# Second attention of two blocks: each logit product of normed queries and keys as three rounded products of halves

## The chip, the cores and the metric

One core of a Trainium2 chip runs the whole program: two transformer blocks on one sequence of 1024 positions with 1024 features. The metric is the device time of one execution in microseconds. The engines are TensorE (PE; its weight loads are listed as PEld), VectorE (DVE), ScalarE (ACT), GpSimd (POOL) and SyncE (SP), which here issues DMAs. Each runs its own instruction list in order and waits for others on counting semaphores.

## The reference

The first block (differential attention, a gated linear recurrence, a convolutional gated feed-forward) is not touched. In the second block the change touches the stick-breaking attention alone: 8 heads of 64 features, queries and keys RMS-normed per head, logits z = q k / 8, and weights from sigmoids and a running product over the keys, back from the query's own position.

```
q = rms_norm(q.reshape(b, s, 8, 64), q_norm_g)        # the same for k
z = einsum('bqhd,bkhd->bhqk', qi, kj) * 64 ** -0.5
log_beta, log_rem = log_sigmoid(z), where(causal, log_sigmoid(-z), 0)
suffix = cumsum(log_rem, reverse) - log_rem
weights = where(causal, exp(log_beta + suffix), 0)
o = einsum('bhqk,bkhd->bqhd', weights, vj)
```

## The kernel before

Activations lie feature-major: 128 features on the partitions, 1024 positions along the free axis. A large product of float32 is made of three rounded products (type fp32r): an operand is split into its rounded value, `hi`, and the remainder, `lo`, and `hi*hi + hi*lo + lo*hi` are added in PSUM. A step of such a product (`k_step`) is three matmuls of 128x128 weights and 512 columns.

The second attention handles the 8 heads in four pairs, called heads p = 0 to 3 here and in the code: the two of a pair lie on partitions 0 to 63 and 64 to 127 (`hh` = 0, 1). `sk[p % 2]` holds queries and keys of pair p in float32, `sv` the values. A pair is walked in 12 segments (`SEGS`, `NSEG` = 12): query blocks j = 0 to 7 of 128 rows; each has a masked segment of 128, 256, 384 or 512 keys, and from j = 4 on a second one of 512 keys. In order the widths are 128, 256, 384, 512, 128, 512, 256, 512, 384, 512, 512, 512.

Software pipeline over segments n. TensorE (the loop over `range(NSEG + 2)`): `logits(p, n + 1)`, `values(p, n - 2)`, then for both `hh` `turn(p, n - 1, hh)` (transposes of the weights) and a few steps of fill: the projections of the next pair (units `U_SB + 3 (p + 1)` on: queries, keys, values; in head 3 units for the short convolution) in numbers given by `sb_slots`: 3 steps in each of the first eight slots of heads 0 to 2, 1 in each of the last eight, and some 1.85 throughout in head 3. ScalarE: two sigmoids a segment (`betas`), copies of the turned weights (`turned_weights`) and of outputs (`out_rows`). VectorE: the scan (`remains`), the masked product (`weights`), and in between the evictions of the fill (`evict`). GpSimd splits the fill's weights: when a half unit of TensorE ends, it makes `w_hi` and then `w_lo` of a later unit (L886, L891), each pass over 128x1024.

`logits` (L1528) makes for each `hh` one float32 matmul of 64 rows, 128 query columns and up to 512 keys, into two PSUM banks of its own.

The norm: sums of squares by TensorE (`head_sums`), root and reciprocal (`head_sqrt`, `head_factor`). In head 0 TensorE broadcasts the factors into PSUM banks (`head_bcast`), and VectorE multiplies queries and keys in two passes of 1024 columns (L2425), each counted in `qk2_ready`; TensorE waits for both, makes the first two logits, turns the values, and does the fill of slots 0 and 1. For pair p + 1 the factors are ready in segment 7 of pair p, and SP sends them through memory into `spread_qk` with one DMA out (L847) and four broadcasts in (L853). VectorE waits for all four (`qk_fac_in`) after segment 10 and makes the same two passes (L2450); TensorE waits for them before the first two logits of the next pair, which it issues when it has turned segment 11.

Of the kernel before, what the change touches and what calls it, by code (L numbers as in the profile page):

```python
# [26 lines left out]
P = 128  # L27
T = 1024
# [280 lines left out]
def bass_two_blocks(nc, io):  # L309
    ctx = ExitStack()  # L310
    with ctx:
# [117 lines left out]
        spread_qk = at("spread_qk", (2, T), -15 * KB)  # L429
        past = at("past", T, TMP)  # L430
# [202 lines left out]
        qk2_ready = sem("qk2_ready")  # L633
        g_sq = sem("g_sq")
# [11 lines left out]
        def _(sp_):  # L646
# [197 lines left out]
            def spread_qk_factors(p):  # L844
# [4 lines left out]
                sp_.wait_ge(qk2_ready, 2 * p)  # L849
# [157 lines left out]
        def _(pe):  # L1007
# [519 lines left out]
            def logits(p, n):  # L1527

                j, k0, w, _ = SEGS[n]
                s = NSEG * p + n  # L1530
                for hh in range(2):
                    if s >= 2:
                        pe.wait_ge(sa_done, 2 * (s - 2) + hh + 1)
                    r = slice(64 * hh, 64 * hh + 64)
                    mm(ps[:, 2 + 2 * (s % 2) + hh, 0:w], sk[p % 2][r, 0, j * P:(j + 1) * P],  # L1535
                       sk[p % 2][r, 1, k0:k0 + w], start=True, stop=True).then_inc(z_mm, 1)
# [41 lines left out]
            pe.wait_ge(qk2_ready, 2)  # L1578
            logits(0, 0)
            logits(0, 1)  # L1580
            for p in range(HEADS):
# [3 lines left out]
                for n in range(NSEG + 2):  # L1585
# [6 lines left out]
                    if n == 0:  # L1592
# [6 lines left out]
                        if p == 0:  # L1599
                            norm_fill(p, slots[0])  # L1600
                        norm_fill(p, slots[1])
                        continue
                    for hh in range(2):
                        if n <= NSEG:
                            turn(p, n - 1, hh)
                        if n == NSEG and hh and more:
                            pe.wait_ge(qk2_ready, 2 * p + 4)
# [75 lines left out]
        def _(dve):  # L1683
# [705 lines left out]

            def remains(p, n, hh):  # L2390
# [33 lines left out]
            for t, gain in enumerate((dcol("qn"), col("kn"))):  # L2424
                stt(sk[0][:, t, :], sk[0][:, t, :], gain, banks(4 - 2 * t), ALU.mult, ALU.mult).then_inc(qk2_ready, 1)  # L2425
            leave_half(U_SB + 2, 1, sv[:, :])
            dve.wait_ge(x_out, 16 * KT)
            for p in range(HEADS):
# [6 lines left out]
                for n in range(NSEG + 1):  # L2435
# [11 lines left out]
                    if p + 1 < HEADS and n == NSEG - 2:  # L2447
                        dve.wait_ge(qk_fac_in, 64 * (p + 1))
                        for t, gain in enumerate((dcol("qn"), col("kn"))):
                            stt(sk[(p + 1) % 2][:, t, :], sk[(p + 1) % 2][:, t, :], gain, spread_qk[:, t, :],  # L2450
                                ALU.mult, ALU.mult).then_inc(qk2_ready, 1)
# [87 lines left out]
        def _(act):  # L2539
# [522 lines left out]

            def square(p, t):
# [5 lines left out]
            for p in range(HEADS):  # L3069
                if p == 0:  # L3070
# [5 lines left out]
                    act.wait_ge(x_out, 16 * KT)  # L3076
                for n in range(NSEG + 2):
# [11 lines left out]
                    if n < NSEG:  # L3089
                        betas(p, n, 0, False)  # L3090
                        betas(p, n, 1, False)
# [187 lines left out]
```

## Time and profile before

| | us |
|---|---|
| median of 3 runs (lowest, highest) | 2808.99 (2807.75, 2810.55) |
| the profiled execution | 2807.14 |
| its span, first to last instruction | 2805.0 |
| TensorE busy in it | 2733.7 (97%) |
| VectorE busy | 1903.6 (68%) |
| GpSimd busy | 1187.2 (42%) |
| ScalarE busy | 1008.6 (36%) |

The second attention runs from about 1574 to 1850 us of the span. A row of a timeline gives the start, the time, the engine, the line, the operation, what it writes and reads with partitions and columns, how many instructions were merged, and in brackets the engine's idle time in front and what ended it. The rows of a float32 matmul come in pairs, since each is made in two passes, and matmul records overlap: the time from one start to the next start is what a matmul occupies.

### The profile page before, as it was taken

The numbers are of one execution on the slowest core, as the hardware profiler recorded it, in microseconds if no ns is written. First come the engines' busy times: TensorE is split into PE (matmuls) and PEld (weight loads), VectorE is DVE, ScalarE is ACT, GpSimd is POOL, SyncE is SP. The second block draws the span as 40 slices with busy tenths as digits, with TensorE's granted clock in tenths as the row PEclk, the third lists the DMA queues.
The fourth block names the chain that finished last, engine by engine and source line by source line (L and its number), as shares of the span: only waits on it lengthen the run. The fifth ranks groups of instructions, "written<-read, shape, count | busy, mean of one in ns | idle before, by whom it ended". The sixth has DMA issues, their size and how long they took to land. (4 is left out here: it accounts for less than half of the span.)

```text
span 2805.0 us, 37303 instructions
## 1 busy us (share of the span) xinstructions
PE 2733.7 (97%) x14818; PEld 2202.1 (79%) x14818; DVE 1903.6 (68%) x2244; ACT 1008.6 (36%) x1482; POOL 1187.2 (42%) x705
## 2 busy tenths in 40 slices
PE   8999999999899999999999999999999999999999
PEld 6888877777678888888888666678778888888887
DVE  7777577776877777667769677855855545554555
ACT  5455533332422222222353355523332232232251
POOL 3111100002467766667665321133464555555553
PEclk9999999999999999999999999999999999999999
DMA  3111011121111111111212111112111111111112
GB/s 124 33 42 42 25 51 39 39 98 35 38 52 57 53 57 49 50 53 57 68 59 88 43 39 39 39 45 105 42 49 53 57 49 50 56 49 54 56 61 75
DMA packets 66118, 152.17 MB, mean 54 GB/s; under 512 B 8120, under 2 KB 12064, under 8 KB 65952
## 3 DMA queue, kind: packets, MB, share of 16 engines
q1 hardware_dynamic: 61632, 135.78, 15.4%
q10 hardware_dynamic: 4320, 14.09, 1.3%
q8 instruction: 115, 1.88, 0.3%
q14 instruction: 51, 0.42, 0.0%
HBM read 138.92 MB, written 8.56 MB: 53 GB/s over the span
## 5 line engine op out<-in xcount | busy, mean ns | idle before, releaser
L1022 PE MATMUL ps<-a_hi,w_hi 128*128 128x512 f32 x1120 | 463.2, 414 | 11.6 <-POOL w_lo L891 10.3
L886 POOL TENSOR_TENSOR w_hi<-w_raw,der 128x1024 fp32r<-128x1024 f32 (+1 forms) x57 | 105.9, 1857 | 864.8 <-PE ps L1024 715.6
L1024 PE MATMUL ps<-a_hi,w_lo 128*128 128x512 f32 x1120 | 439.3, 392 | 0.0
L1023 PE MATMUL ps<-a_lo,w_hi 128*128 128x512 f32 x1120 | 438.3, 391 | 0.0
L933 POOL TENSOR_TENSOR w_lo<-w_raw,w_hi 128x512 fp32r<-128x512 f32 x214 | 324.4, 1518 | 268.5 <-ACT w_hi L2541 268.4
L2209 DVE TENSOR_TENSOR x<-ps,x 128x512 f32<-128x512 f32 x432 | 295.3, 689 | 149.5 <-PE ps L1197 146.3
L2541 ACT ACTIVATE w_hi<-w_raw 128x512 fp32r<-128x512 f32 (+1 forms) x251 | 170.2, 680 | 540.2 <-PE ps L1197 238.5
L1022 PEld LDWEIGHTS ps<-a_hi,w_hi 128*128 128x128 f32 x1120 | 211.7, 189 | 57.5 <-issue 17.3
L1024 PEld LDWEIGHTS ps<-a_hi,w_lo 128*128 128x128 f32 x1120 | 210.8, 188 | 46.4
L933 POOL TENSOR_TENSOR w_lo<-asum,w_hi 128x512 fp32r<-128x512 f32 x114 | 166.1, 1457 | 184.5 <-ACT w_hi L2541 184.5
L1023 PEld LDWEIGHTS ps<-a_lo,w_hi 128*128 128x128 f32 x1120 | 211.8, 189 | 35.3 <-issue 0.2
L2541 ACT ACTIVATE w_hi<-asum 128x512 fp32r<-128x512 f32 x114 | 72.0, 632 | 384.4 <-PE ps L1197 235.9
L1195 PE MATMUL ps<-fb_hid,w_hi 128*128 128x512 f32 x512 | 199.5, 390 | 1.0 <-DVE x L2209 1.0
L1196 PE MATMUL ps<-fb_hid,w_hi 128*128 128x512 f32 x512 | 199.2, 389 | 0.0
L1197 PE MATMUL ps<-fb_hid,w_lo 128*128 128x512 f32 x512 | 199.2, 389 | 0.0
L891 POOL TENSOR_TENSOR w_lo<-w_raw,w_hi 128x1024 fp32r<-128x1024 f32 (+1 forms) x59 | 154.4, 2617 | 70.9 <-DVE de L1855 63.9
L1154 PE MATMUL ps<-fa_comb,w_hi 128*128 128x512 f32 x352 | 138.6, 394 | 4.2 <-DVE fa_comb L2152 4.1
L1155 PE MATMUL ps<-fa_comb,w_hi 128*128 128x512 f32 x352 | 138.0, 392 | 0.0
L1156 PE MATMUL ps<-fa_comb,w_lo 128*128 128x512 f32 x352 | 137.9, 392 | 0.0
L1195 PE MATMUL ps<-fa_hid,w_hi 128*128 128x512 f32 x352 | 137.3, 390 | 0.2 <-DVE x L2209 0.2
L1197 PE MATMUL ps<-fa_hid,w_lo 128*128 128x512 f32 x352 | 136.9, 389 | 0.0
L1196 PE MATMUL ps<-fa_hid,w_hi 128*128 128x512 f32 x352 | 136.9, 389 | 0.0
(403 smaller groups left out, 6228.4 us busy)
## 6 DMA issues: line engine op xcount, KB each, us to landing
w_raw<-in_w_mix SPq DMA_DIRECT2D x54, 512.0 KB, 3.6
w_raw<-in_w_f SPq DMA_DIRECT2D x96, 256.0 KB, 2.6
w_raw<-in_w_gu SPq DMA_DIRECT2D x88, 256.0 KB, 2.6
w_raw<-in_w_ple SPq DMA_DIRECT2D x16, 512.0 KB, 3.6
chunk<-in_w_f SPq DMA_DIRECT2D x32, 256.0 KB, 3.0
chunk<-in_w_dn SPq DMA_DIRECT2D x22, 256.0 KB, 2.9
w_raw<-in_w_dn SPq DMA_DIRECT2D x22, 256.0 KB, 3.0
x<-in_x SPq DMA_DIRECT2D x8, 512.0 KB, 7.6
```

The costliest lines, as they stand in the source:

```text
L891: nc.gpsimd.tensor_tensor(w_lo[:, s, 0:cols[s]], w_raw[:, s, 0:cols[s]], w_hi[:, s, 0:cols[s]].bitcast(F32), ALU.subtract).then_inc(w_spli ...
L933: nc.gpsimd.tensor_tensor(ring(w_lo, r), src, ring(w_hi, r).bitcast(F32), ALU.subtract).then_inc(e_lo, 1)
L1022: mm(ps[:, bank, :], wh, hi[:, k, cols], start=(k == 0), stop=False)
L1023: mm(ps[:, bank, :], wh, lo[:, k, cols], start=False, stop=False)
L1024: last = mm(ps[:, bank, :], wl, hi[:, k, cols], start=False, stop=(k == nk - 1))
L1154: mm(ps[:, bank, :], wh, hi, start=start, stop=False, skip_group_check=True)
L1155: mm(ps[:, bank, :], wh, lo, start=False, stop=False, skip_group_check=True)
L1195: mm(ps[:, bank, :], wh, hi, start=(k == 0), stop=False)
L1196: mm(ps[:, bank, :], wh, lo, start=False, stop=False)
L1197: last = mm(ps[:, bank, :], wl, hi, start=False, stop=(k == NB - 1))
L2209: tt(x[:, u, c], ps[:, 5 + (2 * KT * (ff.group0 + g) + n) % 3, :], x[:, u, c], ALU.add).then_inc(x_add, 1)
L2541: return nc.scalar.activation(out, in_, f, **kw)
```

## The change

Queries and keys are normed by halves of 512 columns (`normed`, VectorE: four passes a head in place of two of 1024). ScalarE rounds each half into `sk_hi` (`rounded_qk`), VectorE subtracts that from the float32 value and writes the rounded remainder to `sk_lo` (`remainders`). Each logit is then three rounded matmuls of 64 rows in place of one in float32: hi*hi, hi*lo, lo*hi, alternating between the two `hh`. Before segments 0 and 4 TensorE waits for the remainders of the first and the second half (`sk_low`). For pair p + 1 the four steps stand behind segments 9 to 12 of pair p in VectorE's list: norming of half 0, its remainders, norming of half 1, its remainders; the wait for the factors moves from segment 10 to 9. ScalarE's copies stand in segment 10 before the turned weights of `hh` = 1, and in segment 12. In head 0 TensorE does the fill of slot 0 ahead of the first logits.

```
@@ tiles
+        sk_hi = [[at("skq_hi_even", T, -7 * KB, F32R), at("skk_hi_even", T, 148 * KB, F32R)],
+                 [at("skq_hi_odd", T, 152 * KB, F32R), at("skk_hi_odd", T, 156 * KB, F32R)]]
+        sk_lo = [at("sk_lo_even", (2, T), S0, F32R), at("sk_lo_odd", (2, T), 128 * KB, F32R)]
@@ SP, spread_qk_factors
-                sp_.wait_ge(qk2_ready, 2 * p)
+                sp_.wait_ge(qk2_ready, 4 * p)
@@ TensorE, logits
-                for hh in range(2):
-                    if s >= 2:
-                        pe.wait_ge(sa_done, 2 * (s - 2) + hh + 1)
-                    r = slice(64 * hh, 64 * hh + 64)
-                    mm(ps[:, 2 + 2 * (s % 2) + hh, 0:w], sk[p % 2][r, 0, j * P:(j + 1) * P],
-                       sk[p % 2][r, 1, k0:k0 + w], start=True, stop=True).then_inc(z_mm, 1)
+                if n in (0, 4):
+                    pe.wait_ge(sk_low, 4 * p + 2 + n // 2)
+                hi, lo = sk_hi[p % 2], sk_lo[p % 2]
+                rows_, keys = slice(j * P, (j + 1) * P), slice(k0, k0 + w)
+                for part in range(3):
+                    for hh in range(2):
+                        if s >= 2 and part == 0:
+                            pe.wait_ge(sa_done, 2 * (s - 2) + hh + 1)
+                        r = slice(64 * hh, 64 * hh + 64)
+                        q = lo[r, 0, rows_] if part == 2 else hi[0][r, rows_]
+                        kk = lo[r, 1, keys] if part == 1 else hi[1][r, keys]
+                        last = mm(ps[:, 2 + 2 * (s % 2) + hh, 0:w], q, kk, start=(part == 0), stop=(part == 2))
+                        if part == 2:
+                            last.then_inc(z_mm, 1)
@@ TensorE, entry of head 0
-            pe.wait_ge(qk2_ready, 2)
+            norm_fill(0, sb_slots(0)[0])
+            pe.wait_ge(qk2_ready, 4)
             logits(0, 0)
             logits(0, 1)
...
                         transposes(sv, 6, sv_tr)
-                        if p == 0:
-                            norm_fill(p, slots[0])
                         norm_fill(p, slots[1])
...
                         if n == NSEG and hh and more:
-                            pe.wait_ge(qk2_ready, 2 * p + 4)
                             logits(p + 1, 0)
@@ VectorE
+            def normed(p, c, factors):
+                cols = slice(c * HALF, (c + 1) * HALF)
+                for t, gain in enumerate((dcol("qn"), col("kn"))):
+                    stt(sk[p % 2][:, t, cols], sk[p % 2][:, t, cols], gain, factors[t][:, cols],
+                        ALU.mult, ALU.mult).then_inc(qk2_ready, 1)
+            def remainders(p, c):
+                cols = slice(c * HALF, (c + 1) * HALF)
+                for t in range(2):
+                    dve.wait_ge(sk_high, 4 * p + 2 * c + t + 1)
+                    tt(sk_lo[p % 2][:, t, cols], sk[p % 2][:, t, cols], sk_hi[p % 2][t][:, cols].bitcast(F32),
+                       ALU.subtract).then_inc(sk_low, 1)
...
-            for t, gain in enumerate((dcol("qn"), col("kn"))):
-                stt(sk[0][:, t, :], sk[0][:, t, :], gain, banks(4 - 2 * t), ALU.mult, ALU.mult).then_inc(qk2_ready, 1)
+            for c in range(2):
+                normed(0, c, [banks(4), banks(2)])
+            remainders(0, 0)
             leave_half(U_SB + 2, 1, sv[:, :])
+            remainders(0, 1)
...
-                    if p + 1 < HEADS and n == NSEG - 2:
-                        dve.wait_ge(qk_fac_in, 64 * (p + 1))
-                        for t, gain in enumerate((dcol("qn"), col("kn"))):
-                            stt(sk[(p + 1) % 2][:, t, :], sk[(p + 1) % 2][:, t, :], gain, spread_qk[:, t, :],
-                                ALU.mult, ALU.mult).then_inc(qk2_ready, 1)
+                    if p + 1 < HEADS:
+                        if n == NSEG - 3:
+                            dve.wait_ge(qk_fac_in, 64 * (p + 1))
+                            normed(p + 1, 0, [spread_qk[:, t, :] for t in range(2)])
+                        elif n == NSEG - 2:
+                            remainders(p + 1, 0)
+                        elif n == NSEG - 1:
+                            normed(p + 1, 1, [spread_qk[:, t, :] for t in range(2)])
+                        elif n == NSEG:
+                            remainders(p + 1, 1)
@@ ScalarE
+            def rounded_qk(p, c):
+                cols = slice(c * HALF, (c + 1) * HALF)
+                for t in range(2):
+                    act.wait_ge(qk2_ready, 4 * p + 2 * c + t + 1)
+                    av(sk_hi[p % 2][t][:, cols], sk[p % 2][:, t, cols], ACT.Copy).then_inc(sk_high, 1)
...
                     head_sqrt(N_QK)
                     act.wait_ge(x_out, 16 * KT)
+                    rounded_qk(0, 0)
+                    rounded_qk(0, 1)
...
                         betas(p, n, 1, False)
+                    if n == NSEG - 2 and p + 1 < HEADS:
+                        rounded_qk(p + 1, 0)
                     if 1 <= n <= NSEG:
                         turned_weights(p, n - 1, 1)
                     if n >= 2:
                         out_rows(p, n - 2)
                     if p + 1 < HEADS:
+                        if n == NSEG:
+                            rounded_qk(p + 1, 1)
```

## Rows read from the trace of the kernel before

**Rows 1.** Timeline of TensorE: the first logits of head 0.

```profile
1574.25 0.93 PE L1535 MATMUL ps<-sk_even 64*128 64x128 f32 x8 [0.99 <-DVE sk_even L2425]
```

**Rows 2.** Timeline of VectorE, head 0, from the scan of segment 10 on.

```profile
1628.89 2.34 DVE L2400 TENSOR_TENSOR_SCAN srem<-sb,past 128x512 f32<-128x512 f32 x2
1631.97 0.29 DVE L2411 TENSOR_TENSOR sa<-sa,ctri 128x128 f32<-128x128 f32 x1 [0.75 <-ACT sa L2541]
...
1633.84 1.27 DVE L2450 SCALAR_TENSOR_TENSOR sk_odd<-sk_odd,der,spread_qk 128x1024 f32<-128x1024 f32 x1
...
1636.23 2.45 DVE L2400 TENSOR_TENSOR_SCAN srem<-sb,srem,past 128x512 f32<-128x512 f32 x2
```

**Rows 3.** Timeline of TensorE: turn of segment 11, head 0.

```profile
1639.32 0.66 PE L1545 MATMUL ps<-ident,sw 128*128 128x128 f32 x4 [1.41 <-DVE sw L2416]
```

**Rows 4.** Timeline of GpSimd, entry of head 0 and segment 3 of head 1.

```profile
1573.34 1.89 POOL L886 TENSOR_TENSOR w_hi<-w_raw,der 128x1024 fp32r<-128x1024 f32 x1 [18.26 <-PE ps L1024]
1575.31 2.39 POOL L891 TENSOR_TENSOR w_lo<-w_raw,w_hi 128x1024 fp32r<-128x1024 f32 x1
...
1659.62 1.89 POOL L886 TENSOR_TENSOR w_hi<-w_raw,der 128x1024 fp32r<-128x1024 f32 x1 [12.00 <-PE ps L1024]
1661.59 3.20 POOL L891 TENSOR_TENSOR w_lo<-w_raw,w_hi 128x1024 fp32r<-128x1024 f32 x1
```

**Rows 5.** Timeline of VectorE: the two scans of segment 3, head 1.

```profile
1660.18 5.68 DVE L2400 TENSOR_TENSOR_SCAN srem<-sb,past 128x512 f32<-128x512 f32 x2
```

**Rows 6.** Timeline of TensorE: fill steps, logits of 512 and of 128 keys.

```profile
1585.06 0.39 PE L1023 MATMUL ps<-a_lo,w_hi 128*128 128x512 f32 x1
1585.29 0.40 PE L1024 MATMUL ps<-a_hi,w_lo 128*128 128x512 f32 x1
1585.62 1.13 PE L1535 MATMUL ps<-sk_even 64*128 64x512 f32 x4
1586.68 0.44 PE L1559 MATMUL ps<-swt,svt 128*64 128x128 f32 x4
...
1591.80 0.49 PE L1535 MATMUL ps<-sk_even 64*128 64x128 f32 x4
1592.23 0.66 PE L1559 MATMUL ps<-swt,svt 128*64 128x128 f32 x8
```

**Rows 7.** Timeline of TensorE: four float32 products on the whole array.

```profile
45.63 3.67 PE L1336 MATMUL ps<-dq_even,swapm 128*128 128x512 f32 x8 [0.52 <-ACT der L2541]
```

**Rows 8.** Timeline, weight loads of the logits of 512 keys, head 1.

```profile
1654.66 0.30 PEld L1535 LDWEIGHTS ps<-sk_odd 64*128 64x128 f32 x4 [0.35 <-issue]
```

**Rows 9.** Timeline of VectorE: the first norming pass of head 0.

```profile
1571.72 1.28 DVE L2425 SCALAR_TENSOR_TENSOR sk_even<-sk_even,der,ps 128x1024 f32<-128x1024 f32 x1 [2.16 <-PE ps L1104]
```

**Rows 10.** Groups by line and shape, ScalarE: busy us, mean ns, idle in front.

```profile
L2541 ACT ACTIVATE w_hi<-w_raw 128x512 fp32r<-128x512 f32 x222 | 139.6, 631 | 472.7 <-PE ps L1197 238.5 <-PE ps L1156 170.3 <-POOL w_raw L964 21.8
```

**Rows 11.** Groups by line and shape, VectorE: a remainder with rounded result.

```profile
L1958 DVE TENSOR_TENSOR mg_lo<-mix,mg_hi 128x1024 fp32r<-128x1024 f32 x4 | 4.9, 1214 | 0.0
```

**Rows 12.** Timeline of TensorE: two long idle times.

```profile
1556.86 0.58 PE L1136 MATMUL ps<-hsm,ident 64*128 64x128 f32 x2 [3.48 <-DVE hsm L2385]
...
2035.65 0.50 PE L1154 MATMUL ps<-fb_comb,w_hi 128*128 128x512 f32 x1 [2.90 <-DVE fb_comb L2152]
```

**Rows 13.** Windows behind those: busy PE, PEld, DVE, ACT, POOL, then granted clock.

```profile
1556.80:1560.20 3.40, 3.34 (x19) 2.92 (x20) 0.16 (x2) 1.02 (x1) 0.00 (x0) 0.50 0.34 123
...
2035.70:2039.10 3.40, 3.00 (x12) 2.12 (x12) 3.40 (x3) 0.99 (x2) 1.73 (x1) 1.00 0.00 0
```

**Rows 14.** Timeline of SP's queue: the four broadcasts of head 0.

```profile
1622.67 2.65 SPq L853 DMA_DIRECT2D spread_qk<-qk_factors  x4
```

**Rows 15.** Answer on the tile `spread_qk`, of all twelve broadcasts.

```profile
DMA to landing us min/median/max: 3.8/4.7/6.0
```

**Rows 16.** Timeline of VectorE: last eviction of values and first weights, head 3.

```profile
1781.27 0.69 DVE L1710 TENSOR_TENSOR sv<-ps,rstd 128x512 f32<-128x512 f32 x1 [3.31 <-PE ps L1024]
...
1786.21 0.29 DVE L2416 TENSOR_TENSOR sw<-sa,srem 128x128 f32<-128x128 f32 x1
```

More of the change, by code:

```diff
@@ L633, in bass_two_blocks @@
         qk2_ready = sem("qk2_ready")
+        sk_high = sem("sk_high")
+        sk_low = sem("sk_low")
         g_sq = sem("g_sq")
```

## The prediction

> **What bounds the kernel now.** First the slices of the page: TensorE is busy in every slice of the second attention (1574 to 1850 us), so an operation that shortens TensorE's queue there shortens the run, unless TensorE waits next for somebody else. Second the timeline of TensorE around the logits, to price them. Third the idle times of TensorE by releaser: of those the change touches, 0.99 us before the first logits, which wait for VectorE's normed queries [rows 1], and 1.41 us late in each of heads 0 to 2, where VectorE, not TensorE, is behind: it runs scan, weights, two norming passes and the next scan without a pause, and TensorE's turn of segment 11 waits for the weights [rows 2, 3]. So the stage has two regimes: TensorE's in segments 0 to 8 and in all of head 3, VectorE's in segments 9 to 11 of heads 0 to 2. Fourth GpSimd's timeline, since VectorE slows beside it [rows 4, 5].
>
> **TensorE: the logits.** A segment's two float32 products of 512 keys take 1.06 us from their start to the next operation's (1585.62 to 1586.68), of 128 keys 0.43 us (1591.80 to 1592.23) [rows 6]. So 0.22 us are fixed and 1.64 ns go to each key. Eight records of float32 products on the whole array (four products, two passes each) take 3.67 us, 0.9 us a product of 512 columns [rows 7]; so in 1.06 us the two 64-row products run side by side, on the upper and lower rows of the array. A rounded product on the whole array follows its predecessor by 0.23 us at 512 columns [rows 6]. No row shows a rounded product on 64 rows. Upper bound on its price: the two heads' products run one after the other, six of 0.23 us. Lower bound: side by side as the float32 ones, three steps of 0.23 us. I take side by side, the nearest rows being the float32 products in the same place: 0.22 + 3 x 0.228 = 0.90 us at 512 keys, 0.16 less than now; in proportion 0.12 less at 384, 0.08 less at 256. At 128 the three streams are short against their weight loads; between 0.05 saved and 0.1 lost I take 0.05 lost. Segments 0 to 8 of a head hold two of 128, two of 256, two of 384 and three of 512: 0.10 - 0.16 - 0.24 - 0.48 = -0.78 us. Segments 9 to 11 (512 each) give 0.48 us more, but in heads 0 to 2 that falls into VectorE's regime and is worth nothing. Sum: 3 x 0.78 + 1.26 = **3.6 us saved**.
>
> Four weight loads of such a pair are all issued and done within 0.30 us of its 1.05 us [rows 8], so the second load of a row group ran beside that group's first pass. The Trainium skill (TensorE: Matmul & The Clock Gate, Part 3, "What overlaps and what doesn't") says that a load overlaps a matmul in flight only when the row groups differ. By that rule each third product would show one more load, about 0.1 us; this row speaks against it, and the consequence is rival D.
>
> **Entry of head 0.** Before: two norming passes of 1024 columns from 1571.72 us [rows 9], TensorE done with its tile at 1574.25 - 0.99 = 1573.26, logits at 1574.25 [rows 1]. After: four passes of 512, then two subtractions, and only then logits. Two passes of 1024 take 1633.84 to 1636.23, 2.39 us [rows 2]; in halves I take 1.26 us a pair, so norming ends at 1574.2. ScalarE's copies (0.63 us each [rows 10]) run beside the second pair and are done in time. But the subtractions read two SBUF tiles, and GpSimd's first pass on a weight tile begins at 1573.34, when TensorE's tile ends, and lasts 1.89 us, the second 2.39 us from 1575.31 [rows 4]. What such a neighbour does is shown at 1660: two scans, whose pair takes 2.34 us alone [rows 2], take 5.68 us [rows 5] over GpSimd's 1.89 and 3.20 us [rows 4]: the first scan waits out the first pass, GpSimd's second pass gets in between, the second scan waits for that. A subtraction of 1024 columns with a rounded result takes 1.21 us [rows 11], so 0.6 at 512. First subtraction 1575.2 to 1575.85, GpSimd to 1578.2, second to 1578.8. TensorE has nine products of moved-up fill in front (9 x 0.23 = 2.1 us, to 1575.35) and then idles 3.5 us instead of 0.99: **+2.5 us**. Bounds: GpSimd doesn't get in between, and the logits start near 1576.4, +0.1; or as taken. What follows (the first turn) is then due later than VectorE and ScalarE need, so nothing else is late.
>
> An idle time of 3.48 us was followed by 3.4 us at a granted clock of 0.50, that is 1.2 GHz of 2.4; one of 2.90 us was not [rows 12, 13]. At 3.5 us I stand at the first: 3.4 us at half speed lose **1.7 us**; the other end is zero.
>
> **Late in heads 0 to 2.** Before, VectorE after the weights of segment 9: scan 2.34, weights 1.87 (1631.97 to 1633.84, after 0.75 idle), norming 2.39, scan of 11 at 1636.23 [rows 2]. After: norming of one half (1.26) comes a segment earlier, a subtraction pair (2 x 0.6 = 1.2) stands after the weights of 10, the rest after the weights of 11. Sum before the scan of 11: 1.26 + 2.34 + 1.87 + 1.2 = 6.7 us. If nothing waited, that would start it at 1628.89 + 6.7 = 1635.6, 0.6 us early, since the idle 0.75 is filled. But the norming now waits for the broadcast factors a segment earlier. Their four DMAs are issued from 1622.67 for 2.65 us [rows 14], the last at about 1624.7; they land 3.8 to 6.0 us after issue, 4.7 in the median [rows 15]. At 6.0 the last is there at 1630.7, while VectorE is free at 1628.85, and the scan starts at 1637.4, 1.2 us late; at 4.7, 1629.4, it is on time. I take 1.2 once and 0.6 in the two other heads: **+2.4 us**, bounds -1.8 and +3.6. GpSimd rests in this stretch, so no collision. ScalarE's two copies (2 x 0.63 [rows 10]) stand in front of the turned weights of segment 9, for which TensorE's values wait; TensorE then reaches its next wait 1.2 us later, but that wait, for the weights of 11, ends later anyway. Cost zero; without the cover 1.2 us a head (rival E). SP's own wait for the old factors to be read (now for four passes) is met a head earlier; nothing queues behind it.
>
> **Entry of heads 1 to 3.** The last subtractions come after the last values of the next head are evicted, just as GpSimd starts its two passes: again blocked once before and once between. From that eviction to the first weights it takes 1781.27 to 1786.50, 5.2 us, in head 3 now [rows 16]. After: GpSimd's first pass to about 1.95, subtraction 0.6, second pass 2.39, subtraction 0.6, two short scans 0.75, mask and weights 0.6: 6.9 us. Head 3 has three fill steps of three products in front of the first turn, and TensorE waits 1.5 us more. Heads 1 and 2 have six, 2.1 us more, which covers it: zero (bound 0.5 each). **+1.5 us**, other end zero.
>
> **Sum.** -3.6 + 2.5 + 1.7 + 2.4 + 1.5 = +4.5 us. The profiled execution took 2807.14 us (span 2805.0), 1.85 under the median of the runs; the difference goes on the median: 2808.99 + 4.5 = **2813.5 us**.
>
> **Rivals.** A is the forecast, chance 0.55, own range 2808 to 2819. B: the waits don't form (GpSimd does not get between two subtractions, the factors land in the median time or sooner): -3.6 + 0.1 - 0.6 x 3 = -5.3, 2803.7 us. For it: the DMA median; against: [rows 5]. Chance 0.17. C, on the other side: rounded products on 64 rows don't run side by side. Then a segment of 512 keys takes 0.22 + 6 x 0.228 = 1.59 us, 0.53 more than now, of 384 0.40, of 256 0.26, of 128 about 0.2 more; segments 0 to 8 cost 3.3 us more a head, head 3 4.9: 14.8, with the waits (8.1) +22.9, 2831.9 us. It decides from the first logits on; against it stands only that float32 products do run side by side. Chance 0.13. D: the third product of each row group shows its weight load, 0.1 us (a third of the 0.30 of [rows 8], where two and two run together) in the 39 pairs of TensorE's regime: +3.9, 2817.4 us. Against it the same row. Chance 0.05. E: ScalarE's copies delay the turned weights of segment 9 uncovered, 1.2 us in three heads: +3.6, 2817.1 us; for it, ScalarE runs in order; against, VectorE is later still. Chance 0.10.
>
> **The numbers.** Some 0.2%, 5.6 us, is what a measurement of this kernel tells from no change: 2803.4 to 2814.6. A crosses it upwards in four of ten cases, C always, D and E mostly: slower 0.44. B reaches the lower line in a third of its cases: faster 0.06. The rest, 0.50, is no difference. 2804 to 2820 us takes in nine tenths of A, D and E and most of B, and leaves out C.
>
> **What would show it.** Right: pairs of the rounded logits start a few ns apart and a segment of 512 takes 0.90 us to the next operation; TensorE idles some 3.5 us before the first logits, released by a subtraction that ran while GpSimd was at its weights, with a granted clock of 0.5 after it; VectorE idles until the DMA of the factors before the first norming half of heads 1 to 3; turn of segment 11 waits 2 to 3 us; head 3's first turn waits 1.5 us. Wrong: 1.6 us a segment (C), 1.0 us (D), two subtractions back to back beside GpSimd (B), waits for ScalarE's turned weights that no later wait swallows (E).

## The result and the profile after

The changed kernel takes 2812.60 us in the median (2810.02 to 2815.49, 22 runs) against 2808.35 us (2807.17 to 2810.55, 22 runs) for the kernel before on the same chip: a ratio of 1.0015, 95% interval 1.0009 to 1.0021. That is 4.25 us more; the forecast was 4.5 more. It lies inside the 0.2% that the forecast called no difference, and the interval leaves no doubt that it is a loss. The profiled execution of after took 2815.49 us (span 2813.4), the longest of its runs, and is 8.35 us over the profiled execution of before (2807.14). Of these, 2.84 us lie ahead of the attention, in code that the change leaves as it is, 5.3 us in the attention and 0.2 us behind it. So the profile shows 1 us more of loss in the attention than the medians show in all.

To place them, the starts of TensorE's turns are counted here from the start of the first head's factor broadcast (1569.70 us before, 1572.54 after). After minus before:

| point | difference, us | what lies in it |
|---|---|---|
| first turn of head 0 | +4.79 | entry of head 0 |
| turn of segment 8, head 0 | +3.97 | logits of head 0: -0.82 |
| first turn of head 1 | +4.70 | late in head 0: +0.73 |
| turn of segment 8, head 1 | +3.90 | logits: -0.80 |
| first turn of head 2 | +5.12 | late in head 1: +1.22 |
| turn of segment 8, head 2 | +4.31 | logits: -0.81 |
| turn of segment 11, head 2 | +5.25 | late in head 2: +0.94 |
| first turn of head 3 | +6.48 | entry of head 3: +1.23 |
| last values of head 3 | +5.32 | logits of head 3: -1.16 |

The logits' stretches in the table begin at the first turn, so in heads 0 to 2 they hold segments 3 to 10; those of segments 0 to 2 fall into the entries.

The logits come first, as TensorE's timeline of after (start, us, engine, line, operation, output<-inputs, array, shape, count, and in brackets the idle time before and who ended it). Six products of 512 keys and then the next operation, to be held against [rows 6], and below them the weight loads (PEld) of the second and third products:

```profile
1593.24 0.51 PE L1547 MATMUL ps<-skk_hi_even,skq_hi_even 64*128 64x512 f32 x2
1593.58 0.40 PE L1547 MATMUL ps<-sk_lo_even,skq_hi_even 64*128 64x512 f32 x2
1593.81 0.40 PE L1547 MATMUL ps<-skk_hi_even,sk_lo_even 64*128 64x512 f32 x2
1594.14 0.33 PE L1572 MATMUL ps<-swt,svt 128*64 128x128 f32 x2
```

```profile
1593.35 0.19 PEld L1547 LDWEIGHTS ps<-sk_lo_even,skq_hi_even 64*128 64x128 f32 x2
1593.58 0.19 PEld L1547 LDWEIGHTS ps<-skk_hi_even,sk_lo_even 64*128 64x128 f32 x2
```

Two products in each row, one per head, start within one step; the steps follow at 0.34 and 0.23 us, and 0.90 us lie between the first start and the next operation, where [rows 6] have 1.06. The Trainium skill (TensorE: Matmul & The Clock Gate, Part 3, "What overlaps and what doesn't") lets a weight load run beside a product only on other rows of the array. The trace does not agree with it: both heads' loads for the second products run from 1593.35 to 1593.54 us, while both first products, begun at 1593.24, are under way, and the second products begin at 1593.58. The 1.0 us that the prediction estimated for that rule (rival D) is not there.

Measured so, from the first start of a pair to the next operation, 512 keys take 0.17 us less than before, 384 keys 0.13 less, 256 keys 0.03 to 0.08 less and 128 keys 0.06 more. Segments 3 to 10 gain 0.98 us by that; 0.16 of it goes into a longer wait for ScalarE within the turn of segment 7 (1.08 us where before had 0.92), and 0.82 are left.

The entry of head 0: VectorE, then GpSimd, then TensorE, then windows (us, then busy PE, PEld, DVE, ACT, POOL with counts, then the granted clock).

```profile
1574.56 0.75 DVE L2405 SCALAR_TENSOR_TENSOR sk_even<-sk_even,der,ps 128x512 f32<-128x512 f32 x1 [2.16 <-PE ps L1109]
...
1576.54 0.74 DVE L2405 SCALAR_TENSOR_TENSOR sk_even<-sk_even,vec,ps 128x512 f32<-128x512 f32 x1
1577.20 1.41 DVE L2413 TENSOR_TENSOR sk_lo_even<-sk_even,skq_hi_even 128x512 fp32r<-128x512 f32 x1
1578.53 2.82 DVE L2413 TENSOR_TENSOR sk_lo_even<-sk_even,skk_hi_even 128x512 fp32r<-128x512 f32 x1
...
1581.88 0.68 DVE L2413 TENSOR_TENSOR sk_lo_even<-sk_even,skq_hi_even 128x512 fp32r<-128x512 f32 x1
```

```profile
1576.17 1.89 POOL L891 TENSOR_TENSOR w_hi<-w_raw,der 128x1024 fp32r<-128x1024 f32 x1 [18.28 <-PE ps L1029]
1578.14 2.67 POOL L896 TENSOR_TENSOR w_lo<-w_raw,w_hi 128x1024 fp32r<-128x1024 f32 x1
```

```profile
1581.50 0.47 PE L1547 MATMUL ps<-skk_hi_even,skq_hi_even 64*128 64x128 f32 x2 [3.37 <-DVE sk_lo_even L2413]
```

```profile
1578.13:1581.50 3.37, 0.00 (x0) 0.03 (x1) 3.37 (x3) 1.12 (x1) 2.67 (x1) 0.79 0.00 0
1581.50:1586.90 5.40, 5.40 (x25) 4.77 (x26) 2.86 (x8) 2.26 (x7) 0.00 (x0) 0.50 0.29 99
```

A subtraction alone takes 0.68 us (1581.88). The first one here takes 1.41 us and ends, at 1578.61, 0.55 us behind GpSimd's first pass (1576.17 + 1.89 = 1578.06); GpSimd's second pass begins at 1578.14, before VectorE's second subtraction, and that one takes 2.82 us and ends 0.54 us behind this pass. This is the pattern of [rows 4, 5] at another place. TensorE idles 3.37 us, against 0.99 in [rows 1], and the next 5.4 us run at a granted clock of 0.50.

Late in head 0, VectorE (against [rows 2]) with the same norming rows of heads 1 and 2, then TensorE (against [rows 3]), then SP and the broadcasts' landing (against [rows 14, 15]):

```profile
1637.23 0.75 DVE L2405 SCALAR_TENSOR_TENSOR sk_odd<-sk_odd,der,spread_qk 128x512 f32<-128x512 f32 x1 [1.60 <-DMA spread_qk<-qk_factors]
...
1643.86 2.46 DVE L2426 TENSOR_TENSOR_SCAN srem<-sb,srem,past 128x512 f32<-128x512 f32 x2
...
1706.71 0.75 DVE L2405 SCALAR_TENSOR_TENSOR sk_even<-sk_even,der,spread_qk 128x512 f32<-128x512 f32 x1 [2.12 <-DMA spread_qk<-qk_factors]
...
1775.79 0.75 DVE L2405 SCALAR_TENSOR_TENSOR sk_odd<-sk_odd,der,spread_qk 128x512 f32<-128x512 f32 x1 [1.73 <-DMA spread_qk<-qk_factors]
```

```profile
1640.64 1.09 PE L1572 MATMUL ps<-swt,svt 128*64 128x128 f32 x16 [1.09 <-ACT swt L2574]
1641.86 0.66 PE L1558 MATMUL ps<-ident,sw 128*128 128x128 f32 x4
...
1646.95 0.44 PE L1558 MATMUL ps<-ident,sw 128*128 128x128 f32 x2 [1.19 <-DVE sw L2442]
```

```profile
1629.63 2.65 SPq L858 DMA_DIRECT2D spread_qk<-qk_factors  x4
```

```profile
DMA to landing us min/median/max: 3.9/4.8/6.1
```

VectorE now stands idle 1.60, 2.12 and 1.73 us until the factors have landed. TensorE's turn of segment 11 waits 1.19 us, less than the 1.41 of [rows 3], but 1.09 us of waiting for ScalarE's turned weights stand in front of it, and 0.13 us at the turn of segment 10. In heads 0 to 2 these three waits together are 2.41, 2.90 and 2.51 us.

The entry of head 3 (against [rows 16]): VectorE's last two subtractions and the first scans, then GpSimd, then TensorE's first turn, which before had waited 0.13 us.

```profile
1789.99 1.88 DVE L2413 TENSOR_TENSOR sk_lo_odd<-sk_odd,skq_hi_odd 128x512 fp32r<-128x512 f32 x1
1791.79 2.87 DVE L2413 TENSOR_TENSOR sk_lo_odd<-sk_odd,skk_hi_odd 128x512 fp32r<-128x512 f32 x1
1794.59 0.73 DVE L2426 TENSOR_TENSOR_SCAN srem<-sb,past 128x128 f32<-128x128 f32 x2
```

```profile
1789.43 1.90 POOL L891 TENSOR_TENSOR w_hi<-w_raw,der 128x1024 fp32r<-128x1024 f32 x1 [30.71 <-PE ps L1029]
1791.40 2.72 POOL L896 TENSOR_TENSOR w_lo<-w_raw,w_hi 128x1024 fp32r<-128x1024 f32 x1
```

```profile
1795.93 0.30 PE L1558 MATMUL ps<-ident,sw 128*128 128x128 f32 x1 [1.46 <-issue]
```

### The profile page after: what moved, and what is told of

It reads as the page before. It is cut to its first block and busy times, and to the rows that moved or that the text cites. A ratio compares the mean times of both kernels' runs of the same rounds, so it can differ in the third digit from the quotient of the medians.

```text
span 2813.4 us, 37540 instructions
## 1 busy us (share of the span) xinstructions
PE 2735.1 (97%) x14914; PEld 2214.7 (79%) x14914; DVE 1917.8 (68%) x2268; ACT 1018.6 (36%) x1498; POOL 1187.3 (42%) x705
```

## The experiments

Each ran 8 to 11 times beside runs of the kernel before; the kernel before had medians of 2808.7, 2808.8 and 2808.3 us in the three groups of four. An interval of a ratio is about 2.5 us wide to each side, so the smaller differences are read from the profiles, at the points of the table above. Where the medians of two groups are held against each other, each is first taken against the kernel before of its own group; after is 4.25 us over its own.

**GpSimd waits at head 0.** `split_unit` makes the two passes of one unit, as the body of `split` did.

```diff
-            split(U_PLE + 2, U_OUT2 - U_PLE - 2)
+            split(U_PLE + 2, U_SB + 4 - U_PLE - 2)
+            for u in range(U_SB + 4, U_SB + 6):
+                if u in (U_SB + 4,):
+                    pool.wait_ge(sk_low, 2)
+                split_unit(u, u % 2, u // 2, False, cols=(T, T))
+            split(U_SB + 6, U_OUT2 - U_SB - 6)
```

> GpSimd's two weight passes at the entry of head 0 start only after VectorE's first two subtractions. Theory (GpSimd between and beside the subtractions makes TensorE's 3.37 us idle time before the first logits, and the 6.8 us at a granted clock of 0.50 follow from it): subtractions of 0.68 us each end near 1578.6 us, the idle time falls to about 0.4 us, the clock stays at 1.00 there, and the run loses the entry's 4.2 to 4.8 us: 2808.0 us, ratio to before 1.000. Rival (the delay is the chain of norming and rounding itself): the idle time stays above 2.5 us and the run at 2812 us. Second rival (GpSimd's passes, now later, stand beside the second subtractions and the first scans and the wait moves to the first turn): idle time gone, but 1 to 2 us at the first turn, 2810 us.

Measured: 2810.9 us, ratio 1.0006 (0.9997 to 1.0015). VectorE, then TensorE:

```profile
1577.05 0.68 DVE L2421 TENSOR_TENSOR sk_lo_even<-sk_even,skq_hi_even 128x512 fp32r<-128x512 f32 x1
1577.65 0.69 DVE L2421 TENSOR_TENSOR sk_lo_even<-sk_even,skk_hi_even 128x512 fp32r<-128x512 f32 x1
...
1578.85 2.00 DVE L2421 TENSOR_TENSOR sk_lo_even<-sk_even,skq_hi_even 128x512 fp32r<-128x512 f32 x1
1580.78 2.88 DVE L2421 TENSOR_TENSOR sk_lo_even<-sk_even,skk_hi_even 128x512 fp32r<-128x512 f32 x1
```

```profile
1578.48 0.33 PE L1555 MATMUL ps<-skk_hi_even,skq_hi_even 64*128 64x128 f32 x2 [0.51 <-DVE sk_lo_even L2421]
...
1584.92 0.30 PE L1566 MATMUL ps<-ident,sw 128*128 128x128 f32 x1 [1.68 <-issue]
```

The mechanism is shown: with GpSimd out of the way the two subtractions take 0.68 us each, the idle time falls from 3.37 to 0.51 us and the slow clock is gone. The second rival is shown too: the next two subtractions, 2.00 and 2.88 us, now collide, and the first turn waits 1.68 us, where after had no wait. At the first turn the loss against before is 1.15 us in place of 4.79.

**Float32 logits in after's schedule.** All rounded products of a segment are replaced by one float32 product per head:

```diff
-                for part in range(3):
-                    for hh in range(2):
...
+                for hh in range(2):
...
+                    mm(ps[:, 2 + 2 * (s % 2) + hh, 0:w], sk_hi[p % 2][0][r, j * P:(j + 1) * P].bitcast(F32),
+                       sk_hi[p % 2][1][r, k0:k0 + w].bitcast(F32), start=True, stop=True).then_inc(z_mm, 1)
```

> The schedule of after is kept (half normings, roundings, subtractions, all waits), but each logit is one float32 product of the high parts; the remainders are computed and not used. Theory (the three rounded products are worth 0.78 us in each of heads 0 to 2 and 1.26 us in head 3): 3.6 us more than after, 2816.2 us, ratio to before 1.0028; a segment of 512 keys takes 1.06 us again. Rival (VectorE sets the pace all along, the products are hidden): 2812.6 us, as after.

Measured: 2816.54 us, ratio 1.0029 (1.0020 to 1.0038): 7.8 over the kernel before, 3.6 more than after was. The pair of 512 keys takes 1.06 us again, and the products' worth is what the forecast had:

```profile
1590.45 1.13 PE L1542 MATMUL ps<-skk_hi_even,skq_hi_even 64*128 64x512 f32 x4
1591.51 0.44 PE L1566 MATMUL ps<-swt,svt 128*64 128x128 f32 x4
```

**ScalarE's order.** In `for n`, `rounded_qk(p + 1, 0)` is moved from in front of `turned_weights(p, n - 1, 1)` to behind it.

> ScalarE's two roundings late in heads 0 to 2 come after both turned weights of segment 9 instead of between them. Theory (TensorE's 1.09 us wait for the turned weights, once a head, is swallowed by its next waits for VectorE's weights): the waits of 1.09 us vanish, those for segments 10 and 11 grow by as much, 2812.6 us, within 0.7 us of after. Rival E (the roundings delay TensorE uncovered): 3 x 1.09 = 3.3 us less, 2809.3 us.

Measured: 2814.52 us, ratio 1.0020 (1.0011 to 1.0029). In head 0 the wait for turned weights is gone, and the turn behind it waits for VectorE instead, 1.25 us where after had 1.09 and 0.13:

```profile
1640.37 0.66 PE L1558 MATMUL ps<-ident,sw 128*128 128x128 f32 x4 [1.25 <-DVE sw L2442]
```

The same in heads 1 and 2, with 1.77 and 2.25 us. So rival E's wait was there and covered. The run is 1.6 us more over its kernel before than after was, outside the 0.7 that the theory allowed. In the profile the attention is 1.4 us longer than after's; 1.3 us of it come in heads 1 and 2, where a stretch of 3.4 us at the half clock follows the wait of 1.77 us and another begins at the end of that of 2.25 us. In head 1, the turn and then a window:

```profile
1709.94 0.66 PE L1558 MATMUL ps<-ident,sw 128*128 128x128 f32 x4 [1.77 <-DVE sw L2442]
```

```profile
1711.62:1715.03 3.41, 3.41 (x23) 2.66 (x21) 3.41 (x5) 1.19 (x3) 0.00 (x0) 0.50 0.00 0
```

**Norming late.**

```diff
-                        if n == NSEG - 3:
+                        if n == NSEG - 2:
                             dve.wait_ge(qk_fac_in, 64 * (p + 1))
                             normed(p + 1, 0, [spread_qk[:, t, :] for t in range(2)])
-                        elif n == NSEG - 2:
-                            remainders(p + 1, 0)
                         elif n == NSEG - 1:
+                            remainders(p + 1, 0)
                             normed(p + 1, 1, [spread_qk[:, t, :] for t in range(2)])
```

ScalarE's roundings go one segment later, behind both turned weights of segment 10.

> The norming of the first halves for heads 1 to 3 stands after the weights of segment 10 again, its roundings after ScalarE's first turned weights of segment 10, the subtractions after the weights of segment 11, ahead of the second norming halves. Theory (VectorE's early wait for the factors, 1.6 us in head 0, and the subtractions ahead of the scan of segment 11 make the late 2.9 us): the scan of segment 11 starts 1.1 us earlier than in the kernel before, TensorE's wait at turn 11 falls to about 0.3 us, some 0.75 us come back before the next head's logits, the 1.09 us waits for the turned weights of segment 9 are gone: 1.3 us less a head, 2808.6 us, ratio to before 1.000. Rival (it is the sum of VectorE's work, which is the same): 2812.6 us or up to 1 us more, as the subtractions now stand in front of the next logits.

Measured: 2806.84 us, ratio 0.9993 (0.9984 to 1.0002); in the profile 6.8 us less than after, 2.1, 2.6 and 2.2 us of it in the late parts of heads 0 to 2. TensorE's turn of segment 11:

```profile
1645.12 0.66 PE L1558 MATMUL ps<-ident,sw 128*128 128x128 f32 x4 [0.35 <-DVE sw L2442]
```

The direction was the theory's, the size was not: more than the 1.3 us a head that it gave. One part of that is plain, TensorE shows no wait ahead of the next head's logits, where the subtractions were to cost 0.75 us.

**The queue's order of the products.** `for hh` is put outside `for part`.

> As after, but a segment's six rounded products go out as three of the one head, then three of the other, in place of alternating. Theory (products of 64 rows run side by side only with a neighbour in the queue on the other rows): only the third and the fourth product overlap, five steps of 0.228 us in place of three, 1.36 us for 512 keys against 0.90; segments 0 to 8 of a head lose 2.7 us, head 3 4.1, together 12 us: 2825 us, ratio to before 1.006. Rival (the order does not matter, the engine pairs them itself): 0.90 us and 2812.6 us, as after.

Measured: 2813.25 us, ratio 1.0018 (1.0009 to 1.0027). The theory fell. TensorE, then a window:

```profile
1601.27 0.50 PE L1547 MATMUL ps<-skk_hi_even,skq_hi_even 64*128 64x512 f32 x2
1601.61 0.40 PE L1547 MATMUL ps<-sk_lo_even,skq_hi_even 64*128 64x512 f32 x2
1601.84 0.40 PE L1547 MATMUL ps<-skk_hi_even,sk_lo_even 64*128 64x512 f32 x2
1602.17 0.44 PE L1572 MATMUL ps<-swt,svt 128*64 128x128 f32 x4
```

```profile
1579.95:1585.35 5.40, 5.40 (x39) 4.28 (x40) 4.39 (x11) 2.69 (x9) 0.00 (x0) 1.00 0.28 99
```

0.90 us as in after, and in each row of two the second product belongs to the head that stands three places behind in the program. The two halves of the array take their products side by side whatever the order. The window answers the one of 0.50 above: here the same 3.35 us of idle time were followed by a full clock, and the first turn of head 0 comes 2.5 us earlier than in after. This prices the slow clock.

**TensorE busy while it waits.**

```diff
             norm_fill(0, sb_slots(0)[0])
+            for _ in range(14):
+                mm(ps[:, 6, :], w_hi[:, 1, 0:P], a_hi[:, 0, 0:HALF], start=True, stop=True)
             pe.wait_ge(qk2_ready, 4)
```

> As after, but TensorE runs 14 products of 512 columns that nobody uses, 3.2 us, into a free bank in place of its 3.37 us idle time before the first logits of head 0. The logits start when they did. Theory (the idle time itself brings the 6.8 us at a granted clock of 0.50, and these cost 1.7 us): the clock stays at 1.00, the run takes 1.7 us less, 2810.9 us, ratio to before 1.0009. Rival (the slow clock costs nothing, since the first turn waits for VectorE and ScalarE anyway): 2812.6 us.

Measured: 2812.91 us, ratio 1.0014 (1.0005 to 1.0023). The clock stays full behind the wait:

```profile
1575.58:1578.97 3.39, 3.15 (x14) 2.29 (x14) 3.39 (x3) 1.08 (x1) 2.69 (x1) 1.00 0.00 0
1578.97:1584.37 5.40, 5.40 (x39) 4.28 (x40) 4.40 (x11) 2.71 (x9) 0.00 (x0) 1.00 0.32 99
```

In the profile the first turn comes 2.5 us earlier than in after, as in the run before; the medians do not show it (4.1 us over before, as after's 4.25 within the interval of 2.5). In this profile the late parts of heads 0 to 2 lose 4.0 us where after's lose 2.9, and head 1 has a stretch at the half clock there. So the clock is shown to stay up, but a gain in time is not.

**GpSimd waits at all entries.** As the first experiment, with waits for all four subtractions of heads 1 to 3.

> As the run in which GpSimd waits for the first subtractions of head 0, and GpSimd also waits, at the entries of heads 1 to 3, for the last subtractions. Theory (GpSimd beside and between the last two subtractions makes the 1.46 us wait at head 3's first turn): that wait falls to 0.2 to 0.5 us, 1.0 to 1.3 us less than with the wait at head 0 alone (2810.9 us): 2809.8 us. Rival (two subtractions of 0.68 us in front of the first scans are enough): the wait stays above 1 us and the run at 2810.9 us. The later passes may move the conflict on to the first scans, as at head 0, where the first turn then waited 1.68 us: then 2811 us.

Measured: 2812.06 us, ratio 1.0011 (1.0002 to 1.0020). The wait at head 3's first turn did not fall, it grew from 1.46 to 1.87 us. VectorE:

```profile
1786.88 0.68 DVE L2421 TENSOR_TENSOR sk_lo_odd<-sk_odd,skk_hi_odd 128x512 fp32r<-128x512 f32 x1
1787.50 2.39 DVE L2434 TENSOR_TENSOR_SCAN srem<-sb,past 128x128 f32<-128x128 f32 x2
1789.82 2.38 DVE L2445 TENSOR_TENSOR sa<-sa,ctri 128x128 f32<-128x128 f32 x1
```

The subtractions are free of GpSimd, but its passes now meet the first scans and a mask product of 128 columns, which takes 0.28 us alone and 2.38 here: the conflict moved, as the last sentence of the expectation allowed. Whether the subtractions' place makes the wait needed the next run.

**The second halves subtracted later.**

```diff
+                    if n == 1 and p:
+                        remainders(p, 1)
...
-                        elif n == NSEG:
-                            remainders(p + 1, 1)
```

> As after, but in heads 1 to 3 the second halves are subtracted after the weights of the head's segment 1 in place of ahead of its first scans. Theory (these two subtractions, blocked by GpSimd's passes, make the 1.46 us at head 3's first turn): that wait falls to 0.25 us, 1.2 us less than after, 2811.4 us. Rival (moved, they delay segment 2 as much): 2812.6 us.

Measured: 2811.28 us, ratio 1.0007 (0.9998 to 1.0016); 1.3 us under after. From the turn of segment 11 in head 2 to head 3's first turn it is now level with before (+0.03 us, after +1.23). The wait is gone, and nothing is lost further on: from there to the last values head 3 gains 1.15 us on before, as in after (1.16). Head 3's first turn:

```profile
1793.55 0.30 PE L1558 MATMUL ps<-ident,sw 128*128 128x128 f32 x1 [0.25 <-issue]
```

**No wait for the factors.**

```diff
-                            dve.wait_ge(qk_fac_in, 64 * (p + 1))
-                            normed(p + 1, 0, [spread_qk[:, t, :] for t in range(2)])
+                            normed(p + 1, 0, [past[:, :] for t in range(2)])
...
                         elif n == NSEG - 1:
+                            dve.wait_ge(qk_fac_in, 64 * (p + 1))
                             normed(p + 1, 1, [spread_qk[:, t, :] for t in range(2)])
```

> As after, but the first norming half of heads 1 to 3 takes a constant tile in place of the broadcast factors and so does not wait for their DMAs (the norming of these halves is left out; the second halves wait and are normed as before). Theory (the DMAs' late landing, 1.6, 2.1 and 1.7 us of VectorE idle in heads 0 to 2 of after, makes the late loss; ScalarE's roundings and the turned weights of segment 9 queue behind it): these idle times go, the waits of 1.09 us for the turned weights shrink, segment 11's turn comes 1.0 to 1.8 us earlier in each head: 2808.4 us, ratio to before 1.000. Rival (the subtraction pair ahead of the scan of segment 11 makes it): 2812.6 us.

Measured: 2807.6 us, ratio 0.9997 (0.9988 to 1.0006), 5.0 under after. VectorE, then TensorE:

```profile
1630.56 0.74 DVE L2405 SCALAR_TENSOR_TENSOR sk_odd<-sk_odd,der,past 128x512 f32<-128x512 f32 x1
```

```profile
1635.66 1.09 PE L1572 MATMUL ps<-swt,svt 128*64 128x128 f32 x16 [1.08 <-ACT swt L2574]
...
1640.52 0.66 PE L1558 MATMUL ps<-ident,sw 128*128 128x128 f32 x4
```

VectorE has no idle time ahead of the norming, and the turn of segment 11 waits for nobody. From the turn of segment 8 to that of 11, each head now gains 0.62 to 0.63 us on the kernel before, where after lost 0.83, 1.32 and 0.94: so the wait for the broadcasts, 1.5 to 2.0 us a head, is the whole of the late loss and more. The subtractions ahead of the scan, the rival, cost nothing that TensorE sees. ScalarE's wait of 1.08 us did not shrink, as the expectation had it; it stayed, and here nothing covers it.

**All of it together.** The late norming with ScalarE's later roundings, GpSimd's wait at head 0, the second halves subtracted behind segment 1's weights in every head, and:

```diff
-            for c in range(2):
-                normed(0, c, [banks(4), banks(2)])
+            normed(0, 0, [banks(4), banks(2)])
             remainders(0, 0)
+            normed(0, 1, [banks(4), banks(2)])
             leave_half(U_SB + 2, 1, sv[:, :])
-            remainders(0, 1)
```

> The late norming of the run at 2806.8 us, and more: at head 0 VectorE subtracts the first halves before it norms the second ones, GpSimd's two passes wait for these subtractions, and the second halves are subtracted only after the weights of segment 1, in every head. Theory (all of the change's loss is where VectorE's new passes stand; instructions that read PSUM are not slowed beside GpSimd): no idle time before the first logits of head 0 and no slow clock there, at most 0.5 us at the first turn, none at head 3's first turn; 4 us less than the late norming at head 0 and 1.3 us at head 3: 2801.8 us, ratio to before 0.9975, which is the rounded products' 3.6 us and what the late norming takes off turn 11. Rival (the first scans of head 0 conflict with the GpSimd passes as before and the first turn waits 1.7 us): 2803.5 us.

Measured: 2800.93 us (2798.14 to 2801.85, 8 runs), ratio 0.9972 (0.9962 to 0.9983): faster than both kernels. The first logits wait 0.59 us, head 0's first turn not at all, head 3's 0.26:

```profile
1575.04 0.33 PE L1555 MATMUL ps<-skk_hi_even,skq_hi_even 64*128 64x128 f32 x2 [0.59 <-DVE sk_even L2413]
...
1778.93 0.30 PE L1566 MATMUL ps<-ident,sw 128*128 128x128 f32 x1 [0.26 <-issue]
```

**The same with float32 logits**, by the edit of the second experiment.

> The schedule of the run at 2800.9 us (late norming, held GpSimd, deferred subtractions), with each logit one float32 product of the high parts; the remainders are computed and not used. Theory (the products are worth 0.78 us a head in segments 0 to 8 and 1.26 us in head 3, as the float32 run on after's schedule showed with 3.8 us; a little more where VectorE no longer sets the pace in segments 9 to 11): 3.6 to 4.5 us more than that run, 2804.9 us. Rival (with the waits gone VectorE is the bound and hides the products): 2801 us.

Measured: 2804.16 us, ratio 0.9986 (0.9977 to 0.9995): 4.2 us under the kernel before, where the run above it was 7.9 under. That is 3.7 us between them, and 4.4 in the profiles' attention. The products keep their worth.

**The kernel before with its norming in halves.**

```diff
-                    if p + 1 < HEADS and n == NSEG - 2:
-                        dve.wait_ge(qk_fac_in, 64 * (p + 1))
+                    if p + 1 < HEADS and n in (NSEG - 2, NSEG - 1):
+                        if n == NSEG - 2:
+                            dve.wait_ge(qk_fac_in, 64 * (p + 1))
+                        cols = slice((n - NSEG + 2) * HALF, (n - NSEG + 3) * HALF)
...
```

Both passes then take these columns, and TensorE waits for the second halves before segment 4.

> The kernel before with its float32 products, only the norming for heads 1 to 3 split: the first halves after the weights of segment 10 as now, the second halves after those of segment 11. Theory (VectorE's two norming passes ahead of the scan of segment 11 make TensorE's 1.41 us wait at its turn): the wait falls to 0.35 us, 3 x 1.06 = 3.2 us less than before, 2805.6 us, ratio 0.9989; then this much of the gain of the late norming has nothing to do with the rounded products. Rival (another wait takes its place): 2808.8 us.

Measured: 2804.99 us, ratio 0.9991 (0.9982 to 1.0000), 3.3 under before. The wait of [rows 3] becomes

```profile
1639.24 0.66 PE L1547 MATMUL ps<-ident,sw 128*128 128x128 f32 x4 [0.35 <-DVE sw L2418]
```

so 3 us of the best run's 7.9 have nothing to do with the rounded products. With the two runs above, the 7.9 are about 3.7 us of rounded products and 4.2 us of order in the queues, 3.3 of which this split alone gives.

## Why the prediction was right

Every term of its likeliest case is there with its cause, and its sum of +4.5 us stands against 4.25 in the medians and 5.3 in the profile. That the sum comes within 0.3 us of the medians is partly luck: some terms were too large and others too small, and one of them, the half clock, is not there in every execution. By its terms, from the profile:

- **Logits**: 3.6 us saved was forecast, 0.82 + 0.80 + 0.81 + 1.16 = 3.6 are there. The float32 runs confirm it by itself (3.6 and 3.7 us, each group against its own kernel before). The prices of the pairs were right to 0.05 us. That the heads' sums meet the forecast 0.78 is chance in part, as they hold segments 3 to 10, not 0 to 8, less the 0.16 us that ScalarE swallows. Taking the float32 pairs as the nearest row for rounded pairs on 64 rows was the decision that mattered; rival C (1.59 us a segment) and D (1.0) are out at 0.90.
- **Entry of head 0, idle time**: +2.5 forecast. In the two profiles with the full clock behind it (other order of products, no factor wait) the first turn comes 2.30 and 2.27 us late. The cause is GpSimd beside and between two subtractions, as said; with GpSimd held back the wait is gone. B (no collision) is out here.
- **Half clock**: 1.7 forecast, 2.5 in after's profile (4.79 less 2.27 to 2.30). This term was mis-sized for the profile, and the prediction's choice by the length of the idle time (3.48 us slow, 2.90 not) does not hold: the slow stretch lasted 5.4 us behind the idle time, not 3.4 as in [rows 13], and it doesn't always come. Among seven profiles with an idle time of 3.35 to 3.38 us here, the clock of the next 5.4 us was 0.50 in three, 0.68 and 0.69 in two, 1.00 in two.
- **Late in heads 0 to 2**: 1.2 + 0.6 + 0.6 = 2.4 forecast, 0.73 + 1.22 + 0.94 = 2.9 there. Cause right, size too small: it took the longest landing once and half of that twice; the VectorE idle times of 1.60, 2.12 and 1.73 us all lie at the long end (1.85 by its own sum). Five other profiles with the same late order (GpSimd waiting at head 0 and at all entries, the queue's order, TensorE busy, second halves later) lose 3.3 to 4.0 us there. Its sign "turn of segment 11 waits 2 to 3 us" is missed: that turn waits 1.2 us, and the 2.4 to 2.9 us are spread over three waits. Without the wait for the factors turn 11 comes 0.6 us earlier than before, which is also the prediction's figure for VectorE, but by another sum: TensorE waits for nobody there, so 1.41 us of wait fall away and 1.08 us for ScalarE are new, and most of the rest is the faster pair of segment 11.
- **Cover of ScalarE's roundings**: cost zero was right for after. The waits of 1.09 us are there, so E's mechanism is real; moved away, they came back behind VectorE's weights. It was a cover and not an absence: once the factor wait is gone, they stand open (1.08 us).
- **Entry of head 3**: 1.5 forecast, 1.23 there, and gone when the subtractions move. Heads 1 and 2 at zero: -0.10 us each from the turn of segment 11 to the next first turn.

What the runs can't settle is how often the half clock came in the 22 timed runs of after: all but the profiled one have no trace, and their mean granted clocks, 0.993 to 0.996 over the whole program, do not place it. The seven profiles' mean loss would be about 1.5 us (three at 2.5, two at about 1.6, two at none), and 5.3 - 2.5 + 1.5 = 4.3 us would fit the medians' 4.25. That is an estimate, and not shown: with the late loss of those five profiles in place of after's it would be 4.7 to 5.4.

## What to carry to other kernels

Price an added pass by where it stands and which other engine is at the SBUF (the on-chip memory of the tiles) then: the same subtraction cost 0.68 us alone and 2.8 us with GpSimd's weight pass let in ahead of it, and moving it behind the next weights made it free. Before a consumer is moved a step earlier, look up when its data lands: here VectorE's 1.6 to 2.1 us of waiting for a DMA cost heads 0 to 2 about what their faster products gave (0.73 to 1.22 us against 0.8). And where a change needs its work cut in halves, try the halves without the change too: 3.3 us were in the old kernel for the taking. Most of all, put the passes right before judging the products: the same rounded products were a loss of 4.25 us in one order and part of a gain of 7.9 in another.

## What was not expected of the hardware

- Products on the upper and the lower 64 rows of the array run side by side even when the program has three of the one ahead of three of the other: 0.90 us for 512 keys in either order.
- VectorE's passes that read one tile from SBUF and the other from PSUM keep their 0.74 us beside GpSimd's pass (the norming at 1576.54 of after, beside the pass from 1576.17), while those with both inputs in SBUF go from 0.68 to 1.4 to 2.9 us. The Trainium skill (SBUF — State Buffer, "SBUF: two separate sides") has this as a port pair that VectorE with two SBUF inputs and GpSimd hold in turn for a whole instruction; these rows agree.
- The same idle time of TensorE, 3.35 to 3.38 us at the same place, was followed by a half clock in five profiles and by none in two. Nor did it take an idle time of that length: in the run with ScalarE's order changed, a wait of 1.77 us was followed within 1.7 us by a stretch at 0.50, and the one of 2.25 us ended in such a stretch.
